# Causal mask of the prompt attention: added by a product on TensorE or by an addition on VectorE

**Profiler page.** The page is one execution under the profiler, slowest core; times in us unless marked ns, Lnnn a source line. Parts: engine busy times, 40 slices in busy tenths (PEclk is TensorE's granted clock), DMA queues, the critical chain, the costliest instruction groups (busy, mean ns, idle before and its releaser), DMA issues. The chain is left out here.

```text
span 3004.7 us, 53821 instructions
## 1 busy us (share of the span) xinstructions
PE 2900.0 (97%) x19328; PEld 2722.0 (91%) x19328; DVE 1858.4 (62%) x3538; ACT 986.8 (33%) x1688; POOL 364.9 (12%) x389
## 2 busy tenths in 40 slices
PE   8989899999988999999999989989989999999998
PEld 5656699999978999999999988979989999999998
DVE  3446577777755666655666667853356666666665
ACT  3457555555543322222222232221132222222221
POOL 1005000000000000000000056730000000000000
PEclk9999999999988999999999998989999999999999
DMA  3010032222211211111111042352111111111111
GB/s 114 31 22 37 27 87 76 73 74 79 76 57 30 61 43 42 43 47 42 42 44 54 31 146 61 88 151 65 54 52 54 43 42 49 42 47 50 42 35 71
DMA packets 262266, 174.43 MB, mean 58 GB/s; under 512 B 77977, under 2 KB 247658, under 8 KB 261818
## 3 DMA queue, kind: packets, MB, share of 16 engines
q1 hardware_dynamic: 261882, 171.85, 19.4%
q10 hardware_dynamic: 192, 0.13, 0.0%
HBM read 149.49 MB, written 22.29 MB: 57 GB/s over the span
## 5 line engine op out<-in xcount | busy, mean ns | idle before, releaser
L1708 PE MATMUL f_up<-h_hi,f_wu_hi 128*128 128x352 f32 x2112 | 459.7, 326 | 16.8 <-DVE h_lo L2211 15.2
L1708 PE MATMUL f_up<-h_hi,f_wu_lo 128*128 128x352 f32 x2112 | 456.9, 324 | 0.0
L1708 PE MATMUL f_up<-h_lo,f_wu_hi 128*128 128x352 f32 x2112 | 456.5, 324 | 0.0
L1708 PEld LDWEIGHTS f_up<-h_hi,f_wu_hi 128*128 128x128 f32 x2112 | 361.1, 190 | 18.0 <-issue 15.7
L1708 PEld LDWEIGHTS f_up<-h_hi,f_wu_lo 128*128 128x128 f32 x2112 | 364.1, 189 | 0.0
L1708 PEld LDWEIGHTS f_up<-h_lo,f_wu_hi 128*128 128x128 f32 x2112 | 360.5, 189 | 0.0
L2124 ACT ACTIVATE f_conv<-f_u_row,f_taps 128x1056 f32<-128x1056 f32 x88 | 111.8, 1270 | 754.5 <-DVE f_u_row L2241 754.5
L2310 DVE TENSOR_TENSOR resid<-resid,f_down 128x352 f32<-128x352 f32 x528 | 271.2, 519 | 110.0 <-PE f_down L2070 108.1
L2070 PE MATMUL f_down<-f_a_hi,f_wd_hi 128*128 (+1 forms) x960 | 317.1, 330 | 7.6 <-DVE resid L2310 6.7
L2070 PE MATMUL f_down<-f_a_hi,f_wd_lo 128*128 (+1 forms) x960 | 309.6, 322 | 0.0
L2070 PE MATMUL f_down<-f_a_lo,f_wd_hi 128*128 (+1 forms) x960 | 309.2, 322 | 0.0
(11 more groups left out here) (436 smaller groups left out, 5517.4 us busy)
## 6 DMA issues: line engine op xcount, KB each, us to landing
f_wu<-ffn_w_up SPq DMA_DIRECT2D x86, 512.0 KB, 3.7
ca_cache<-cache_ckv SPq DMA_DIRECT2D x256, 128.0 KB, 2.0
raw<-ffn_w_down SPq DMA_DIRECT2D x44, 512.0 KB, 4.0
raw<-ssm_w_out SPq DMA_DIRECT2D x16, 512.0 KB, 3.9
s_spill<-resid SPq DMA_DIRECT2D x8, 528.0 KB, 10.3
s_u<-sm_ut SPq DMA_DIRECT2D x8, 528.0 KB, 2.7
resid<-s_spill SPq DMA_DIRECT2D x8, 528.0 KB, 8.4
pj_xb<-x_prompt SPq DMA_DIRECT2D x8, 512.0 KB, 3.2
```

The source lines that it names most:

```text
L1708: mm = nc.tensor.matmul(out(c), w, x(c), start=(first and n == 0), stop=(last and n == 2))
```

**Timings so far.**

| | before |
|---|---|
| time, median of 3 runs | 3013.93 us (3013.61 to 3014.43) |
| profiled execution: time / span | 3006.48 / 3004.7 us |
| PE matmul busy, whole span | 2900.0 us (97%) |
| DVE busy, whole span | 1858.4 us (62%) |
| ACT busy, whole span | 986.8 us (33%) |
| first scores of the prompt attention start | 203.5 us |
| last diagonal block's addition starts | 350.7 us |

**Reference program.**

```python
def causal_attend(q, k, v, q_pos, k_pos):
    s = jnp.einsum('...qhd,...khd->...hqk', q, k).astype(jnp.float32) * (QK_HEAD ** -0.5)
    mask = k_pos[None, :] <= q_pos[:, None]
    s = jnp.where(mask, s, jnp.finfo(jnp.float32).min)
    p = jax.nn.softmax(s, axis=-1).astype(v.dtype)
    return jnp.einsum('...hqk,...khd->...qhd', p, v)
```

**Change tried.** Each row's scores are now left open for accumulation in their last piece, and a product of the identity with the mask is accumulated into the diagonal block of the PSUM tile behind them. VectorE's addition of the mask to the diagonal block and the drain behind it go; the wait for the mask moves from VectorE to TensorE's first row.

```diff
                 for c in range(0, (i + 1) * P, 512):
                     w = min(512, (i + 1) * P - c)
-                    mm = nc.tensor.matmul(scores[:, n % 2, c:c + w], qT[:, h, i * P:(i + 1) * P],
-                                          kT[:, h, c:c + w], start=True, stop=True)
+                    nc.tensor.matmul(scores[:, n % 2, c:c + w], qT[:, h, i * P:(i + 1) * P],
+                                     kT[:, h, c:c + w], start=True, stop=(c + 512 < (i + 1) * P))
+                if n == 0:
+                    pe.wait_ge(mask_made, 1)
+                mm = nc.tensor.matmul(scores[:, n % 2, i * P:(i + 1) * P], ident[:, :], mask[:, :], start=False, stop=True)
                 mm.then_inc(s_done, 1)
...
         def _(dve):
-            dve.wait_ge(mask_made, 1)
-
             def row_least(n):
                 i = rows_at(n // 2)
                 dve.wait_ge(s_done, n + 1)
-                nc.vector.tensor_tensor(scores[:, n % 2, i * P:(i + 1) * P], scores[:, n % 2, i * P:(i + 1) * P],
-                                        mask[:, :], ALU.add)
-                dve.drain()
                 nc.vector.tensor_reduce(least[:, n % 2:n % 2 + 1], scores[:, n % 2, 0:(i + 1) * P], AXX, ALU.min).then_inc(least_done, 1)
```

**Forecast.** The prediction took TensorE to pace the score rows: 16 us for the added products, less 2 to 3 us given back, is about +13 us, so 3014 + 13 = 3027 us, with a range of 3020 to 3033 us.

**Outcome.** The edit hardly moved the run time (+0.32%).

The changed kernel takes 3019.33 us against 3012.19 us for the kernel before (medians of 13 runs each), 7.1 us more. The ratio of the times, worked out from the runs and not the quotient of these two medians (1.0024), is 1.0032 with a 95% interval of 1.0021 to 1.0042: slower, by 6.3 to 12.7 us. One run of the changed kernel, 3578.38 us at a mean granted clock of 0.745, was in a slow state and is not part of this ratio. The other times of one kernel still lie up to 11 us apart, so the interval is wide; the profile shows the stage by itself.

The account below looks back on a forecast made before the run.

Parts of the forecast that it names:

- TensorE as the limit: In the score rows' stretch, TensorE sets the pace: its matmuls are busy 146.77 of 149.00 us, VectorE 94.31, ScalarE 102.75.
- The rival of the forecast: Each row's chain holds the 64 rows; each gains 0.12 to 0.17 us, kernel near 3005 us; chance of faster 0.04.
- The price of a product: On TensorE, each of 64 rows pays 0.20 us for 128 more columns plus 0.05 us of exposed weight loading: 16 us.
- The 2 to 3 us given back: Without VectorE's addition the row's chain gets 0.37 us shorter and 0.20 to 0.25 longer, so some TensorE waits shrink.
- The sum: Whole kernel: about +13 us, 3014 + 13 = 3027 us, range 3020 to 3033 us; chance of slower 0.87.
- the later stages: Behind the barrier that ends this stage, later stages move by as much as the stage, about +13 us.

**Why the kernel became slower, and where the prediction held.**

**The main cause.** The kernel is slower because TensorE paces this stage and each of the 64 rows now holds one more fp32 product of 128 columns, which adds 0.22 us to the work that TensorE does one piece after the other: 64 x 0.22 = 14.1 us. About 2.6 us of it vanish in moments in which TensorE stood waiting anyway; the stage became 11.5 us longer in the profile (150.98 to 162.45 us), and the kernel 1.0032 times as long (1.0021 to 1.0042), some 9.6 us. With the product accumulated twice, the second one cost another 0.22 us a row and the kernel 1.0096 of before (1.0072 to 1.0120). With identity and mask in bf16, and the copies for it done before the first scores, the product took 0.06 us a row, and the time was that of before within its interval (1.0002, 0.9985 to 1.0019).

**TensorE as the limit: right.** The forecast rested on TensorE's 146.77 us of matmuls in 149 us and on kinds of matmul that follow one another without a gap. The removal alone, with no product in its place, shortened the stage by only 2.0 us, though it takes 64 x 0.37 = 24 us of addition and drain from VectorE. The rival of the forecast was that the chain of each row, from scores through minimum and exponentials to the turns, sets the pace and hands each saved microsecond to the end (a kernel near 3005 us); it would have needed some 24 us there.

**The price of a product: the term was somewhat too large.** The forecast read 0.20 us from two score rows that differ by 128 columns and put 0.05 us on top for a weight load that would be exposed, 16 us in all. Measured are 0.22 us: at most 0.02 us come on top, as the load starts 0.21 us before the product, while the scores still run, and 64 products are 14.1 us. This is the step that was mis-sized, by 2 us. Even the 0.02 us may come from the pair of rows that was read: in the kernel before, the scores of a step's second row take 1.72 us with 1024 columns and 0.43 us with 256, so 128 columns are 0.215 us on average.

```profile
244.56 1.88 PE L995 MATMUL pa_scores<-kT,qT 96*128 96x512 f32 x4
246.28 0.28 PE L1007 MATMUL pa_turn<-ident,pa_probs 128*128 128x128 f32 x1
...
274.47 0.60 PE L995 MATMUL pa_scores<-kT,qT 96*128 96x256 f32 x2
274.90 0.49 PE L1007 MATMUL pa_turn<-ident,pa_probs 128*128 128x128 f32 x3
```

The second of two products with the same weights also took 0.22 us, so it is not the change from one set of weights to another that is paid.

A bf16 product of 128 columns took 0.06 us from start to start, at a granted clock of 1.00. The Trainium skill, "TensorE: Matmul & The Clock Gate", section "Back-to-back issue gap", gives about 56 ns at the higher clock for an isolated one, and about 81 ns for each in a stream of weight loads and matmuls. The trace, which has single bf16 products between fp32 matmuls, agrees with the first figure. That the fp32 product takes about three and a half times as long, in two instructions, is read from the traces.

**The 2 to 3 us given back: the size held, the reason only in part.** The forecast gave them to a row's chain that becomes shorter when VectorE's addition goes. The stage did give back 14.1 - 11.5 = 2.6 us. But with the product kept and VectorE's addition put back behind it, the stretch from the first spread on took 142.89 us against 142.62 us without the addition, and the 58 products scored in that stretch are 12.8 us, of which 142.89 - 132.46 = 10.4 us showed: 2.4 us were given back with nothing taken from VectorE. So the product mostly fills time in which TensorE waited: its weight loads for the scores waited 3.7 us for exponentials before, 1.9 us after, and 1.8 us with the addition put back. The same few waits can be removed by the other half of the change as well (2.0 us when it is made alone), but they are there only once; taking VectorE's addition away beside the product was worth 0.3 us.

**The sum.** Forecast was +13 us to 3027 us, between 3020 and 3033; the direction was right, and the size a little too large. The measured median, 3019.33 us, lies just under the lower end, beside a kernel before of 3012.19 us in the same set of runs (3013.93 when the forecast was made); the ratio of 1.0032 applied to 3013.93 is 3023.6 us. The forecast also let the later stages move by as much as this one. The profile shows 10.0 us at the end of the span and 11.5 us at the end of the stage; the rest of the span behind the stage took 2650.2 us before, 2648.8 us after, and between 2644.2 and 2651.7 us in the four other variants, whose code there is the same, so that 1.4 us stays within what the later stages vary on their own and isn't explained further.

**What to carry to other kernels.**

Moving work from an engine with slack to the engine that paces a stage costs nearly its full price (here 11.5 of 14.1 us), even when it looks like "one small matmul": multiply the start-to-start time of such an instruction at its data type by the count, and hold against it only the waits of the pacing engine that the trace shows, not the busy time of the engine relieved. Read the price from two neighbours of the same kind that differ by the piece in question. If such a product has to be on TensorE, an identity and a mask need no fp32: in bf16 the same edit cost 0.06 instead of 0.22 us a row.

**What the runs showed of the hardware that was not expected.**

The granted clock at the start of this stage changed from profile to profile. In the stretch from 196 to 203 us, in which TensorE was busy for 4.94 to 4.97 of 7 us, it was 0.50 to 0.54 in all six. In the profiles of the kernel before, the changed kernel and the one without any mask it was back at 0.96 to 1.00 in the next 5 us. With the product twice it was 0.50 until 212 us and between 0.57 and 0.86 until 224 us, and with bf16 it was 0.50 until 220 us, with TensorE busy all the time; that cost 7.7 and 9.1 us. With product and addition together it went back to 1.00 and fell once more to 0.59 between 212 and 216 us. The Trainium skill, "TensorE: Matmul & The Clock Gate", section "What's actually happening", says that the number of matmuls that run at the lower clock at a kernel's start varies from run to run; here it is seen at the start of a stage in the middle of one. Such a difference is nearly as large as the effect of the change, so two profiles are best compared from a point behind it on, as the stretch from the first spread on was here.

Whole runs show it too. Among the 25 runs of the kernel before that were made beside the other variants, the seven with a mean granted clock of 0.976 took 3015.0 to 3017.1 us, and the eight with 0.980 took 3003.8 to 3006.5 us. The changed kernel took 3024.5 to 3027.1 us in its four runs at 0.976 and 3016.5 to 3018.3 us in its five at 0.980. So at the same clock, though in two sets of runs, the change costs some 10 to 12 us, as in the profile. Where in the kernel the clock of these runs was lower, the record does not show.
